# Second latent batch: page loads regrouped over three queues, and its scores moved ahead of two state-space steps

## The chip, the cores and the metric

The kernel runs on one core of one Trainium2 chip. The metric is the device time of one execution in microseconds (us); less is better. Engines: TensorE (PE), VectorE (DVE), ScalarE (ACT), GpSimd (POOL) and SyncE (SP), which only issues transfers.

## The reference

One inference step of a two-layer decoder trunk in float32, for a prompt of 256 tokens and for 8 requests of 4 new tokens with 1024 past positions in a paged cache. Layer 0 (dilated window attention and block-selected attention) and both expert mixers ("peer") are not touched by the change. Layer 1 has two branches whose outputs are joined by one output projection:

```
C: S5 state space: bu = B u; s = scan(a, bu); y = Re(C s) + D u; z = gelu(y); out = z * sigmoid(z W_glu + b)
D: latent attention, for each of 8 requests:
   c = 8 pages of the latent cache (128 positions x 128) and the new latents
   k_rope = 8 pages of rope keys (128 positions x 32) and the new ones
   s = (q_nope . rms(c W_uk) + q_rope . k_rope) / sqrt(96);  p = softmax(mask(s));  o = p (c W_uv)
```

The kernel computes D for the requests in absorbed form: queries times W_uk against the latents themselves, a scale for each key, and values taken from the latents before W_uv.

## The kernel before, in words

Each engine runs a program of its own in the order in which it is written; between engines there are only semaphores. There is no planner: the order of layer 1's end is written out by hand, once for TensorE and once for VectorE, with ScalarE's to match.

**Pages.** For each request b there are three tiles: `CKPT[b]` (latents turned, for the scores), a quarter of `KPP0` (rope keys, for the scores) and `CKPV[b]` (latents, for the values), each of 8 pages. A page is one DMA: `pages_of` reads the page's number into a register and issues the transfer (L449 and L450). Pages of `CKPT` and `CKPV` have 64 KB, those of `KPP0` 16 KB. SP, POOL and ACT each issue a part. The tiles share memory with others: `KPP0` holds the rope keys of requests 0 to 3 and then of 4 to 7, so those wait until the first scores are computed (`sd_scores` 1); `CKPV[6]` and `CKPV[7]` lie where `CKPV[0]` and `CKPV[1]` were, and wait for the first values (`pages_used` 4).

**Latent attention of the requests** goes in two batches, r = 0 and r = 1, of four requests: on TensorE `latent_scores(r)` waits for all latents and rope keys of its batch and then fills five banks, VectorE's `latent_scores(r)` scales and adds them and says `sd_scores`, ScalarE takes the exponentials, TensorE turns them (`latent_turn`), multiplies with the values (`latent_values`, which waits for `CKPV`), VectorE scales the result (`latent_out`), TensorE turns it (`latent_out_turn`), VectorE copies it (`latent_out_turned`).

**The state space of the prompt** goes in four quarters, g = 0 to 3: on VectorE `states_products(g)`, `states_scan(g)`, `states_turn_back(g)` (which says `quarter_ready`); on TensorE then `states_out(g)`; on VectorE `out_of_states(g)`. Behind quarter 3 come the gated unit, the output projection and the peer mixer of layer 1. SP issues the output weights `W_OUT1` when quarter 3 is turned back.

The two are interleaved. On TensorE: `latent_values(0)`, `states_out(0)`, `latent_out_turn(0)`, `states_out(1)`, `latent_scores(1)`, `states_out(2)`, `latent_turn(1)`, `latent_values(1)`, `states_out(3)`, `latent_out_turn(1)`. On VectorE: `latent_out_turned(0)`, products 2, out 1, scan 2, turn back 2, `latent_scores(1)`, products 3, scan 3, out 2, turn back 3, `latent_out(1)`, out 3.

In the profile L450 is a page load, L458 another load, L1864 and L1867 are VectorE's helpers for two operations, L2511 to L2518 are the products, L2524 the scan, L2530 to L2536 the turn back, L1870 `out_of_states`; on TensorE L1430 are the scores, L1447 the turn, L1459 the values, L773 (of `s_turned`, `s_states`), L1404 and L1406 are `states_out`.

Of the kernel before, what the change touches and what calls it, by code (L numbers as in the profile page):

```python
# [19 lines left out]
P = 128  # L20
# [7 lines left out]
PAGES = PAST // PAGE  # L28
# [11 lines left out]
DH, DN, DR = 8, 64, 32  # L40
# [99 lines left out]
def build(nc, I, O, stop=4):  # L140
    ctx = ExitStack()
    with ctx:
# [287 lines left out]
        KPP0 = r3.take(PAGES, P)  # L430
# [23 lines left out]
        def _(sp):  # L454
# [118 lines left out]
            if live(3):  # L573

                sp.wait_ge(sem("v_used"), NGR)
                load(GROW, I["grow"].partition_broadcast(P), "x_then_odd_loaded1")
                load(COS, I["cos"], "x_then_odd_loaded1")
                load(SIN, I["sin"], "x_then_odd_loaded1")
                load(W_UQ, I["mla_w_uq"], "const_then_w_uq_loaded")
                load(W_UK, I["mla_w_uk"], "tbls_then_odd_small_loaded")  # L580
                load(W_UV, I["mla_w_uv"], "tbls_then_odd_small_loaded")
                load(GQN, I["mla_g_qn"].partition_broadcast(P), "tbls_then_odd_small_loaded")
                load(GQR, I["mla_g_qr"].partition_broadcast(P), "tbls_then_odd_small_loaded")
                load(GKN, I["mla_g_kn"].partition_broadcast(P), "tbls_then_odd_small_loaded")
                load(GKNP, I["mla_g_kn_col"], "tbls_then_odd_small_loaded")
                sp.wait_ge(sem("x_updated"), 2)
                load(TBLD, I["tbld"], "tbls_then_odd_small_loaded")
                load(DSKIP, I["s5_d"], "tbls_then_odd_small_loaded")
                load(BGLU, I["s5_b_glu"], "tbls_then_odd_small_loaded")
                load(S0, I["state_c"], "tbls_then_odd_small_loaded")  # L590
                load(W_UKT, I["mla_w_ukt"], "tbls_then_odd_small_loaded")
                load(W_GLU, I["s5_w_glu"], "tbls_then_odd_small_loaded")
                sp.wait_ge(sem("s5_bt_ready"), 5)
                pages_of(sp, CKPT[4], I["pool_ckv"][:, :, 0:P], 4, "latents_loaded1")
                sp.wait_ge(sem("latents_ready"), 3)
                for t, rows, _ in TILES:
                    s = "prompt" if t < 2 else "sample"
                    a, b = (t * P, t * P + P) if t < 2 else (0, NS)
                    store(O[f"d_ckv_{s}"][a:b, :], Z2[0:rows, t, CQ:CQ + CKV])
                    store(O[f"d_kpe_{s}"][a:b, :], Z2[0:rows, t, CQ + CKV:])  # L600

                for b in (0, 1):
                    pages_of(sp, KPP0[DR * b:DR * b + DR], I["pool_kpe"], b, "latents_loaded0")

                sp.wait_ge(sem("ut_ready"), 4)
                load(TBLDN, I["tbldn"], "tbl0_then_tbldn_loaded")
                pages_of(sp, CKPT[5], I["pool_ckv"][:, :, 0:P], 5, "latents_loaded1")
                sp.wait_ge(sem("qct_ready"), 10)
                for b in (0, 1):
                    pages_of(sp, CKPT[b], I["pool_ckv"][:, :, 0:P], b, "latents_loaded0")  # L610

                sp.wait_ge(sem("qg_ready"), 1)
                for b in (0, 1, 2):
                    pages_of(sp, CKPV[b], I["pool_ckv"][:, :, P:2 * P], b, "values_loaded0")

                sp.wait_ge(sem("sd_scores"), 1)
                pages_of(sp, KPP0[0:DR], I["pool_kpe"], 4, "latents_loaded1")
                pages_of(sp, CKPT[7], I["pool_ckv"][:, :, 0:P], 7, "latents_loaded1")
                pages_of(sp, CKPV[5], I["pool_ckv"][:, :, P:2 * P], 5, "values_loaded1")

                sp.wait_ge(sem("pages_used"), 4)
                for b in (6, 7):
                    pages_of(sp, CKPV[b], I["pool_ckv"][:, :, P:2 * P], b, "values_loaded1")
                sp.wait_ge(sem("samples_ready"), 1)
                sp.wait_ge(sem("quarter_ready"), 5)
                sp.wait_ge(sem("sd_scores"), 2)
                sp.wait_ge(sem("bu_ready"), 36)
                for n in range(2):
                    load(W_OUT1[n], I["od_w_out"][:, :, 512 * n:512 * n + 512], f"w_in0_then_out_loaded{n + 1}")
                for k, n in enumerate(("c_re", "c_im")):  # L630
                    store(O[f"{n}_prompt"], LASTP[:, k, :])
                    store(O[f"{n}_sample"], LASTS[:, k, :, :])
# [17 lines left out]
        def _(pool):  # L650
# [74 lines left out]
            if live(3):  # L725

                pool.wait_ge(sem("latents_ready"), 3)
                for b in (2, 3):
                    pages_of(pool, KPP0[DR * b:DR * b + DR], I["pool_kpe"], b, "latents_loaded_by_pool0")

                pool.wait_ge(sem("qct_ready"), 10)
                for b in (2, 3):
                    pages_of(pool, CKPT[b], I["pool_ckv"][:, :, 0:P], b, "latents_loaded_by_pool0")
                sample_states()

                pool.wait_ge(sem("sd_scores"), 1)
                pages_of(pool, CKPV[3], I["pool_ckv"][:, :, P:2 * P], 3, "values_loaded_by_pool0")
                pages_of(pool, KPP0[2 * DR:3 * DR], I["pool_kpe"], 6, "latents_loaded_by_pool1")
                pages_of(pool, CKPT[6], I["pool_ckv"][:, :, 0:P], 6, "latents_loaded_by_pool1")
                pages_of(pool, CKPV[4], I["pool_ckv"][:, :, P:2 * P], 4, "values_loaded_by_pool1")  # L740
            if live(4):
                peer(1)

# [2 lines left out]
        def _(pe):  # L746
# [526 lines left out]
            def odd():  # L1273
# [144 lines left out]
                def latent_scores(r):  # L1418
                    if r == 0:
                        pe.wait_ge(sem("qabs_ready"), 1)  # L1420
                    pe.wait_ge(sem(f"latents_loaded{r}"), 16 * (4 + 2 * r) * PAGES)
                    pe.wait_ge(sem(f"latents_loaded_by_pool{r}"), 16 * (4 - 2 * r) * PAGES)
                    for lat in (True, False):
                        for c in range(2):
                            bank = to_dve()
# [50 lines left out]
                latent_values(0)  # L1476
                states_out(0)
                latent_out_turn(0)
                states_out(1)
                latent_scores(1)  # L1480
                states_out(2)
                latent_turn(1)
                latent_values(1)
                states_out(3)
                latent_out_turn(1)
# [23 lines left out]
        def _(act):  # L1509
# [205 lines left out]
            def odd():  # L1715
# [89 lines left out]
                latent_turn(0)  # L1805
                states_in(3)
                act.wait_ge(sem("pages_loaded"), 16)
                for b in (5, 7):
                    pages_of(act, KPP0[DR * (b - 4):DR * (b - 3)], I["pool_kpe"], b, "latents_loaded1")
                latent_exp(1)  # L1810
                latent_turn(1)
                for m in range(4):
# [23 lines left out]
        def _(dve):  # L1836
# [566 lines left out]
            def odd():  # L2403
# [210 lines left out]
                states_turn_back(1)  # L2614
                out_of_states(0)
                latent_out_turned(0)
                states_products(2)
                out_of_states(1)
                states_scan(2)
                states_turn_back(2)  # L2620
                latent_scores(1)
                states_products(3)
                states_scan(3)
                out_of_states(2)
# [188 lines left out]
```

## Time and profile before

| | us |
|---|---|
| median of 3 runs | 2317.46 (2311.55 to 2320.6) |
| the profiled execution | 2311.55 |
| its span, first to last instruction | 2309.6 |
| TensorE busy | 2008.9 (87%) |
| VectorE busy | 1149.0 (50%) |
| ScalarE busy | 649.3 (28%) |
| GpSimd busy | 992.2 (43%) |
| mean granted clock of TensorE | 0.940 of 2.4 GHz |

The profiled execution is the fastest of the three; 1.95 us of its time lie outside the span. A busy share is an average over all stages. What a change in one stage is worth has to be read from the order of time in that stage, so the timelines of the engines are the views to look at. The granted clock has two levels, 1.0 (2.4 GHz) and 0.50 (1.2 GHz); a number between is a mixture within its stretch.

### The profile page before, as it was taken

Reading aid. Unit: us, or ns where it says so; the run is one execution under the profiler, and the core shown is the slowest. Engines: PE = TensorE matmul, PEld = TensorE weight load, DVE = VectorE, ACT = ScalarE, POOL = GpSimd, SP = SyncE. Lnnn points to the kernel's source line nnn. Section 1 sums busy time; section 2 is a strip of 40 time slices with the busy share of each in tenths; the row PEclk is TensorE's granted clock in tenths of the full one; section 3 lists DMA queues with packets and bytes.
Section 4 is the critical chain, followed back from the end, with each engine's and each line's share of the span. In section 5 each row is a group of like instructions: output and inputs, shape, how many; then the busy total and the mean of one; then the engine's idle time right before and its main releaser. Section 6 shows DMA issues by size and latency. Waiting matters only on the chain.

```text
span 2309.6 us, 38589 instructions
## 1 busy us (share of the span) xinstructions
PE 2008.9 (87%) x14393; PEld 1485.6 (64%) x14393; DVE 1149.0 (50%) x3460; ACT 649.3 (28%) x984; POOL 992.2 (43%) x862
## 2 busy tenths in 40 slices
PE   8789899999998668888888789999999986777777
PEld 4554899999997323333357447999999973223332
DVE  2554699623333532477555825996233333233333
ACT  1332344555552000111124113445455520000000
POOL 0111468840003666666613404688400036666665
PEclk9899999999999898999997789999999999888888
DMA  6474434555556999999942334354555569999998
GB/s 238 156 278 139 156 111 158 161 160 168 165 165 222 348 359 386 362 355 376 347 160 62 87 117 156 106 160 155 165 164 165 164 220 360 359 358 360 370 358 320
DMA packets 180491, 529.91 MB, mean 229 GB/s; under 512 B 22066, under 2 KB 49874, under 8 KB 180050
## 3 DMA queue, kind: packets, MB, share of 16 engines
q0 software_dynamic: 86912, 310.29, 36.7%
q1 hardware_dynamic: 92626, 216.90, 28.5%
q8 instruction: 115, 1.88, 0.3%
q14 instruction: 70, 0.57, 0.1%
q10 hardware_dynamic: 768, 0.26, 0.0%
HBM read 524.69 MB, written 2.69 MB: 228 GB/s over the span
## 4 chain that ended last, share of the span: by engine, by line
PE 67%; DVE 9%; another core or an unknown queue 8%; POOL 5%; issue 5%; DMA 3%; ACT 2%; SPq 1%; DVEq 0%; ACTq 0%
PE bank L954 11%; PE bank L956 10%; PE bank L955 10%; PE bank L1018 8%; PE bank L773 8%; PE bank L994 4%; POOL u_low L711 3%; PE bank L1096 2%; PE bank L1036 2%; DVE i_one_hot L2189 2%; POOL v_slot L720 1%; DMA v_slot<-in_peer_v,v_rows 1%; PE bank L983 1%; PE bank L1246 1%
## 5 line engine op out<-in xcount | busy, mean ns | idle before, releaser
L720 POOL DMA_INDIRECT v_slot<-in_peer_v,v_rows x417 | 393.0, 943 | 683.4 <-PE bank L956 441.1
L954 PE MATMUL bank<-h_parts,u_high 128*128 128x288 f32 x2048 | 607.2, 296 | 8.0 <-POOL u_low L711 6.4
L955 PE MATMUL bank<-h_parts,u_high 128*128 128x288 f32 x2048 | 604.4, 295 | 0.0
L956 PE MATMUL bank<-h_parts,u_low 128*128 128x288 f32 x2048 | 602.8, 294 | 0.0
L954 PEld LDWEIGHTS bank<-h_parts,u_high 128*128 128x128 f32 x2048 | 384.1, 188 | 11.8 <-POOL u_low L711 9.8
L956 PEld LDWEIGHTS bank<-h_parts,u_low 128*128 128x128 f32 x2048 | 385.8, 188 | 0.0
L955 PEld LDWEIGHTS bank<-h_parts,u_high 128*128 128x128 f32 x2048 | 384.6, 188 | 0.0
L1595 ACT CAST u_high<-u_slot 128x1024 fp32r<-128x1024 f32 x256 | 268.8, 1050 | 400.7 <-PE bank L956 242.4
L711 POOL TENSOR_TENSOR u_low<-u_slot,u_high 128x1024 fp32r<-128x1024 f32 x120 | 321.3, 2687 | 93.5 <-ACT u_high L1595 93.4
L1018 PE MATMUL bank<-v_slot,weight_columns 128*32 128x512 f32 x1412 | 286.1, 700 | 55.6 <-issue 27.5
L2169 DVE TENSOR_TENSOR u_low<-u_slot,u_high 128x1024 fp32r<-128x1024 f32 x136 | 166.7, 1226 | 277.7 <-ACT u_high L1595 277.7
L1018 PE MATMUL bank<-v_slot_of_columns,weight_columns 128*32 128x512 f32 x636 | 238.0, 656 | 66.7 <-DVE weight_columns L2196 55.1
L2182 DVE TENSOR_SCALAR i_one_hot<-bank,keep 128x512 f32<-128x512 f32 x144 | 108.0, 751 | 326.9 <-remote 204.3
L2189 DVE SCALAR_TENSOR_TENSOR i_one_hot<-keep,i_pairs,bank 128x128 f32<-128x128 f32 x576 | 165.5, 344 | 122.3 <-PE bank L994 66.4
L994 PE MATMUL bank<-hidden_rows,i_one_hot 128*128 128x128 f32 x1152 | 165.5, 287 | 27.4 <-DVE i_one_hot L2182 16.8
L1625 ACT ACTIVATE hidden_rows<-bank 128x288 f32<-128x288 f32 x256 | 181.1, 707 | 10.3 <-PE bank L956 10.3
L994 PEld LDWEIGHTS bank<-hidden_rows,i_one_hot 128*128 128x128 f32 x1152 | 147.2, 196 | 55.1 <-issue 32.2
L720 POOL DMA_INDIRECT v_slot_of_columns<-in_peer_v,v_rows x159 | 149.9, 943 | 71.4 <-issue 44.5
L1018 PEld LDWEIGHTS bank<-v_slot,weight_columns 128*32 128x32 f32 x1412 | 53.7, 118 | 158.0 <-issue 154.6
L706 POOL TENSOR_TENSOR w_q_low<-w_q,w_q_high 128x1024 fp32r<-128x1024 f32 x24 | 57.2, 2392 | 172.5 <-ACT w_q_high L1605 172.5
L1018 PEld LDWEIGHTS bank<-v_slot_of_columns,weight_columns 128*32 128x32 f32 x636 | 41.0, 113 | 137.0 <-issue 69.6
L1691 ACT ACTIVATE key_squared<-bank 128x512 f32<-128x512 f32 x64 | 38.2, 597 | 300.0 <-PE bank L1036 235.8
(402 smaller groups left out, 2413.8 us busy)
## 6 DMA issues: line engine op xcount, KB each, us to landing
u_slot<-in_peer_ut SPq DMA_DIRECT2D x256, 512.0 KB, 3.5
w_q<-in_peer_w_q SPq DMA_DIRECT2D x8, 2048.0 KB, 13.6
region<-in_cache_a_kt SPq DMA_DIRECT2D x8, 960.0 KB, 12.7
region<-in_cache_a_v SPq DMA_DIRECT2D x8, 960.0 KB, 11.5
v_slot<-in_peer_v,v_rows POOLq DMA_INDIRECT x417
region<-in_ev_w_in SPq DMA_DIRECT2D x3, 2048.0 KB, 15.8
region<-in_pool_kv POOLq DMA_DIRECT2D x40, 128.0 KB, 5.2
ckv_t_norm<-in_pool_ckv SPq DMA_DIRECT2D x64, 64.0 KB
```

The costliest lines, as they stand in the source:

```text
L711: pool.tensor_tensor(ULOW[e % 4], US[e % 4], UHIGH[high_slot(e)].bitcast(F32), ALU.subtract).then_inc(sem("u_split_by_pool"), 1)
L720: pool.indirect_dma_start(out=VS[l][slot], out_offset=None, in_=v_rows, in_offset=bass.IndirectOffsetOnAxis(ap=IDX[:, at:at + 1], axis=0)) ...
L773: ins = pe.matmul(out, lhsT, rhs, start=(n == 0), stop=(n == len(pairs) - 1))
L954: pe.matmul(bank, uh, HR[:, 0, c, :], start=(c == 0), stop=False)
L955: pe.matmul(bank, uh, HR[:, 1, c, :], start=False, stop=False)
L956: ins = pe.matmul(bank, ul, HR[:, 0, c, :], start=False, stop=(c == KC - 1))
L994: ins = pe.matmul(out, OH1[:, q % 2, i, :], HID[:, :, hidden_column(t), :], start=True, stop=True)
L1018: ins = pe.matmul(banks[6 - 2 * kind + h][32 * i:32 * i + 32, :], WZ[:, 4 * (q % 4) + i, 31 - j:63 - j], slots[i][:, 512 * h:512 * h + 512 ...
L1595: act.copy(UHIGH[high_slot(e)], US[e % 4]).then_inc(sem("u_high"), 1)
L1625: act.activation(HID[:, e // ROWS, :, e % ROWS], banks[4 + e % 4][:, 0:NT], ACT.Gelu_apprx_tanh).then_inc(sem("gelu_done"), 1)
L2169: dve.tensor_tensor(ULOW[e % 4], US[e % 4], UHIGH[high_slot(e)].bitcast(F32), ALU.subtract).then_inc(sem("u_split_by_dve"), 1)
L2189: step(dve.scalar_tensor_tensor(out=OH1[:, q % 2, i, :], in0=iota, scalar=I2T[:, t:t + 1], in1=banks[2 + q % 2][:, i * P:i * P + P], op0=A ...
```

## The change

It does four things. The page loads of the second batch are dealt out anew: `CKPT[4]` and `CKPT[5]` are no longer issued early by SP; `CKPT[4]` comes late in SP's queue, `CKPT[5]` goes to ACT, the rope keys of request 5 go to SP and those of 7 to POOL, and `CKPT[7]` is split between SP and POOL. Within SP and POOL the values of some requests now stand ahead of latents. The small mask `TBLDN` is issued after the latents of requests 0 and 1. TensorE's wait counts follow the new split. And `latent_scores(1)` is computed before `states_out(1)` on TensorE and before `states_products(2)` on VectorE, with `latent_turn(1)` and `out_of_states(1)` each moved by one place.

```diff
@@ SP
                 load(W_GLU, I["s5_w_glu"], "tbls_then_odd_small_loaded")
-                sp.wait_ge(sem("s5_bt_ready"), 5)
-                pages_of(sp, CKPT[4], I["pool_ckv"][:, :, 0:P], 4, "latents_loaded1")
                 sp.wait_ge(sem("latents_ready"), 3)
...
                     pages_of(sp, KPP0[DR * b:DR * b + DR], I["pool_kpe"], b, "latents_loaded0")
 
-                sp.wait_ge(sem("ut_ready"), 4)
-                load(TBLDN, I["tbldn"], "tbl0_then_tbldn_loaded")
-                pages_of(sp, CKPT[5], I["pool_ckv"][:, :, 0:P], 5, "latents_loaded1")
                 sp.wait_ge(sem("qct_ready"), 10)
                 for b in (0, 1):
                     pages_of(sp, CKPT[b], I["pool_ckv"][:, :, 0:P], b, "latents_loaded0")
+                load(TBLDN, I["tbldn"], "tbl0_then_tbldn_loaded")
 
                 sp.wait_ge(sem("qg_ready"), 1)
                 for b in (0, 1, 2):
                     pages_of(sp, CKPV[b], I["pool_ckv"][:, :, P:2 * P], b, "values_loaded0")
 
                 sp.wait_ge(sem("sd_scores"), 1)
-                pages_of(sp, KPP0[0:DR], I["pool_kpe"], 4, "latents_loaded1")
-                pages_of(sp, CKPT[7], I["pool_ckv"][:, :, 0:P], 7, "latents_loaded1")
+                for b in (4, 5):
+                    pages_of(sp, KPP0[DR * (b - 4):DR * (b - 3)], I["pool_kpe"], b, "latents_loaded1")
                 pages_of(sp, CKPV[5], I["pool_ckv"][:, :, P:2 * P], 5, "values_loaded1")
 
                 sp.wait_ge(sem("pages_used"), 4)
-                for b in (6, 7):
-                    pages_of(sp, CKPV[b], I["pool_ckv"][:, :, P:2 * P], b, "values_loaded1")
+                pages_of(sp, CKPV[6], I["pool_ckv"][:, :, P:2 * P], 6, "values_loaded1")
+
+                pages_of(sp, CKPT[4], I["pool_ckv"][:, :, 0:P], 4, "latents_loaded1")
+                pages_of(sp, CKPT[7][:, 0:4], I["pool_ckv"][:, :, 0:P], 7, "latents_loaded1", 0, 4)
+                pages_of(sp, CKPV[7], I["pool_ckv"][:, :, P:2 * P], 7, "values_loaded1")
@@ GpSimd
                 pages_of(pool, CKPV[3], I["pool_ckv"][:, :, P:2 * P], 3, "values_loaded_by_pool0")
-                pages_of(pool, KPP0[2 * DR:3 * DR], I["pool_kpe"], 6, "latents_loaded_by_pool1")
+                for b in (6, 7):
+                    pages_of(pool, KPP0[DR * (b - 4):DR * (b - 3)], I["pool_kpe"], b, "latents_loaded_by_pool1")
+                pages_of(pool, CKPV[4], I["pool_ckv"][:, :, P:2 * P], 4, "values_loaded_by_pool1")
+
                 pages_of(pool, CKPT[6], I["pool_ckv"][:, :, 0:P], 6, "latents_loaded_by_pool1")
-                pages_of(pool, CKPV[4], I["pool_ckv"][:, :, P:2 * P], 4, "values_loaded_by_pool1")
+                pages_of(pool, CKPT[7][:, 4:8], I["pool_ckv"][:, :, 0:P], 7, "latents_loaded_by_pool1", 4, 4)
@@ TensorE
-                    pe.wait_ge(sem(f"latents_loaded{r}"), 16 * (4 + 2 * r) * PAGES)
-                    pe.wait_ge(sem(f"latents_loaded_by_pool{r}"), 16 * (4 - 2 * r) * PAGES)
+                    pe.wait_ge(sem(f"latents_loaded{r}"), 16 * (4 * PAGES + 4 * r))
+                    pe.wait_ge(sem(f"latents_loaded_by_pool{r}"), 16 * (4 * PAGES - 4 * r))
...
                 latent_out_turn(0)
+                latent_scores(1)
                 states_out(1)
-                latent_scores(1)
+                latent_turn(1)
                 states_out(2)
-                latent_turn(1)
                 latent_values(1)
@@ ScalarE
-                for b in (5, 7):
-                    pages_of(act, KPP0[DR * (b - 4):DR * (b - 3)], I["pool_kpe"], b, "latents_loaded1")
+                pages_of(act, CKPT[5], I["pool_ckv"][:, :, 0:P], 5, "latents_loaded1")
@@ VectorE
                 latent_out_turned(0)
+                latent_scores(1)
                 states_products(2)
+                states_scan(2)
                 out_of_states(1)
-                states_scan(2)
                 states_turn_back(2)
-                latent_scores(1)
                 states_products(3)
```

## Rows read from the trace of the kernel before

**Rows 1.** The page: the chain of work that ended last, by engine.

```profile
PE 67%; DVE 9%; another core or an unknown queue 8%; POOL 5%; issue 5%; DMA 3%; ACT 2%; SPq 1%; DVEq 0%; ACTq 0%
```

**Rows 2.** Timeline of VectorE: start, duration, instruction, count, idle before it.

```profile
1280.14 0.15 DVE L1867 TENSOR_SCALAR region<-region 128x1 f32<-128x1 f32 x1
...
1305.65 0.69 DVE L2511 TENSOR_TENSOR s_turned<-s_turns,s_states 128x512 f32<-128x512 f32 x1 [0.24 <-DVE mla_sample_ct L2598]
...
1311.51 0.48 DVE L1870 SCALAR_TENSOR_TENSOR s_out<-s_in,s_skip,bank 128x256 f32<-128x256 f32 x1 [1.91 <-PE bank L1406]
...
1314.89 0.69 DVE L2530 TENSOR_TENSOR s_turned<-s_turns,s_tmp 128x512 f32<-128x512 f32 x1
...
1319.14 1.52 DVE L1864 TENSOR_TENSOR mla_sample_scores<-key_scale,bank 128x512 f32<-128x512 f32 x2
...
1325.42 0.69 DVE L2511 TENSOR_TENSOR s_turned<-s_turns,s_states 128x512 f32<-128x512 f32 x1
...
1329.41 2.63 DVE L2524 TENSOR_TENSOR_SCAN s_tmp<-s_par,s_turned 128x128 f32<-128x128 f32 x8
1332.08 0.48 DVE L1870 SCALAR_TENSOR_TENSOR s_out<-s_in,s_skip,bank 128x256 f32<-128x256 f32 x1
1332.81 0.69 DVE L2530 TENSOR_TENSOR s_turned<-s_turns,s_tmp 128x512 f32<-128x512 f32 x1 [0.25 <-DVE s_out L1870]
...
1341.13 0.48 DVE L1870 SCALAR_TENSOR_TENSOR s_out<-s_in,s_skip,bank 128x256 f32<-128x256 f32 x1 [3.42 <-PE bank L1406]
```

**Rows 3.** Timeline of SP's queue; last, ns of one page issue (min/median/max).

```profile
1184.99 8.06 SPq L450 DMA_DIRECT2D ckv_t_pages<-in_pool_ckv  x8
...
1219.42 0.42 SPq L458 DMA_DIRECT2D mask_new<-in_tbldn  x1
...
1286.62 7.95 SPq L450 DMA_DIRECT2D ring<-in_pool_kpe  x8
...
1304.52 26.31 SPq L450 DMA_DIRECT2D ckv_pages<-in_pool_ckv  x24
1337.16 1.31 SPq L458 DMA_DIRECT2D w_out<-in_od_w_out  x2
...
L450 SPq DMA_DIRECT2D ckv_pages<-in_pool_ckv x48: 337/338/607, 1259.3 to 1330.5; - x48
```

**Rows 4.** Timeline of POOL: first and last of 32 page loads.

```profile
1281.58 0.57 POOL L450 DMA_DIRECT2D ckv_pages<-in_pool_ckv  x1 [3.56 <-issue]
...
1317.59 0.53 POOL L450 DMA_DIRECT2D ckv_pages<-in_pool_ckv  x1 [0.62 <-issue]
```

**Rows 5.** Timeline of ACT: its page loads.

```profile
1291.18 16.04 ACTq L450 DMA_DIRECT2D ring<-in_pool_kpe  x16
```

**Rows 6.** Timeline of TensorE.

```profile
1271.61 3.46 PE L1430 MATMUL bank<-ckv_t_pages,ring 128*32 128x512 f32 x16
1274.99 1.92 PE L1430 MATMUL bank<-ring,q_rope 32*32 32x512 f32 x16
...
1304.08 0.64 PE L773 MATMUL bank<-s_turned,s_c 128*32 128x128 f32 x2 [3.40 <-DVEq L1861]
...
1332.46 3.64 PE L1459 MATMUL bank<-ckv_pages,mla_sample_probs_t 128*32 128x128 f32 x64 [1.71 <-DMA ckv_pages<-in_pool_ckv]
...
1336.92 0.38 PE L773 MATMUL bank<-s_turned,s_c 128*32 128x128 f32 x2 [0.42 <-DVEq L1861]
```

**Rows 7.** Stretches: length, PE, PEld, DVE, ACT, POOL busy; PEclk, DMA share, GB/s.

```profile
1272.60:1273.60 1.00, 1.00 (x12) 0.26 (x8) 0.00 (x0) 0.00 (x0) 0.92 (x3) 0.50 0.22 66
...
1308.00:1312.00 4.00, 4.00 (x27) 2.00 (x27) 2.04 (x4) 0.00 (x0) 1.79 (x4) 0.50 0.40 119
...
1332.00:1336.00 4.00, 3.54 (x64) 2.89 (x64) 3.68 (x8) 2.20 (x4) 0.00 (x0) 0.50 0.02 5
1336.00:1340.00 4.00, 3.58 (x46) 2.06 (x42) 1.39 (x6) 0.00 (x0) 0.00 (x0) 0.98 0.32 79
```

**Rows 8.** All page loads (L450), from issue to landing.

```profile
DMA to landing us min/median/max: 1.5/1.9/3.0
```

## The prediction

> **What bounds the kernel now.** I read the page first: TensorE carries 67% of the chain that ended last, VectorE 9% [rows 1]. That is an average over stages, so it doesn't say what a change inside layer 1 is worth. The change touches only the stretch in which the state-space scan and the second batch of latent attention (`latent_scores(1)`, requests 4 to 7) are interleaved, about 1280 to 1342 us of the span. For that I read the timeline of VectorE, then of TensorE, then the three queues that issue page loads.
>
> On VectorE nearly everything from 1305.65 to 1337 us is back to back: products of quarter 2, scan and turn back of quarter 2, the second scores, then the same three for quarter 3 [rows 2]. It stands still once, 1.91 us ahead of `out_of_states(1)` at 1311.51, for TensorE's `states_out(1)`, which started only at 1304.08 and ran 7.4 us, with the clock at 0.50 [rows 2, 6, 7]. After quarter 3 one wait of 3.42 us stands for `states_out(3)` [rows 2]; then come the gated unit and the output projection. So here VectorE sets the pace, with no slack: whatever holds it up holds up the end.
>
> **Page loads are limited by issue.** Each page of the latent pool is a DMA of its own, with a register load ahead of it. On SP, 40 pages (8 + 8 + 24) lie between 1286.62 and 1330.83: 39 gaps in 43.9 us, the last issue itself taking 0.34, so 1.125 us a page [rows 3]. On POOL 32 pages start from 1281.58 to 1317.59: 31 gaps, 1.16 us a page [rows 4]. ACT issues 16 in 16.04 us, 1.0 each [rows 5]. A page lands 1.9 us after its issue (median, 1.5 to 3.0) [rows 8]; the last SP page of before, started at 1330.5, let TensorE go on at 1332.46 [rows 6]: 2.0 us. The DMA engines are 0.40 busy in such a stretch [rows 7], so it's the count of pages in a queue that matters, not bytes (the row of 8 rope keys and the row of 24 value pages, four times as large, differ little: 7.95 - 0.34 over 7 gaps is 1.09 a page, 26.31 - 0.34 over 23 is 1.13).
>
> In before, the pages that the second scores need were ready at about 1310.2: POOL's `CKPT[6]` ends 8 pages ahead of its last, 1317.59 - 8 x 1.16 = 1308.3, plus 1.9 [rows 4, 8]. VectorE wanted the scores only at 1319.14 [rows 2]. The eight pages of `CKPT[4]` (1184.99) and those of `CKPT[5]` (behind 1219.42) had gone long before, while SP had nothing else to do [rows 3].
>
> **The change, part by part.**
>
> 1. Early part of SP. `CKPT[4]` and `CKPT[5]`, 16 pages, leave it. Both lay in gaps: behind the first (ended at 1193.05) SP waits for `latents_ready`, behind the second for `qct_ready`, and with either gone it only waits longer. 0. `TBLDN` goes behind the first latent pages; its issue of 0.42 us [rows 3] pushes the values by that. VectorE needs it ahead of the first scores, which TensorE starts at 1271.61 [rows 6], and it now stands 24 pages ahead of 1286.62, near 1259.6: 0. The values of batch 0 end with POOL's `CKPV[3]`, which stays first in its queue: 0.
>
> 2. SP after `sd_scores` 1. SP gets there at 1286.62 + 0.42 = 1287.04, not at 1280.3, since it's still issuing values. In its queue then: rope keys of requests 4 and 5 (16 pages), `CKPV[5]` (8), a wait for `pages_used` 4 (set by the first values, for which SP's own pages were through by 1286.6; SP gets there at 1287.04 + 24 x 1.125 = 1314: 0), `CKPV[6]` (8), `CKPT[4]` (8), half of `CKPT[7]` (4), and last `CKPV[7]` (8). The second scores need all up to that half: page 44 of the queue. It starts at 1287.04 + 43 x 1.125 = 1335.4, and lands at **1337.4**. In before the last SP page that the scores needed was number 16.
>
> 3. POOL: `CKPV[3]` (8), rope keys 6 and 7 (16), `CKPV[4]` (8), `CKPT[6]` (8), half of `CKPT[7]` (4), so also 44: 1281.58 + 43 x 1.16 = 1331.5, landed at 1333.4. Late as well, but SP is later. ACT issues 8 pages in place of 16, done near 1299; its next work, the exponentials, waits for the scores anyway: 0.
>
> 4. The order on TensorE and VectorE. `latent_scores(1)` comes before `states_out(1)` and before `states_products(2)`. Both engines work in order. TensorE is through with `latent_out_turn(0)` near 1300.7 and VectorE with `latent_out_turned(0)` at 1305.41 [rows 2]; both then stand at the second scores until T = 1337.4. Queued behind it on TensorE are `states_out(1)` and the turn, on VectorE the whole of quarters 2 and 3. If the pages were there by 1305, this part alone would gain at most the 1.91 us wait at `out_of_states(1)`, since VectorE would come to it a whole scores (6.3 us) later; the rest of its work stays the same.
>
> 5. From T on. In batch 0 TensorE started the scores at 1271.61 and VectorE's last operation of them ended at 1280.29: 8.7 us, of which the first 3.4 were at the low clock already (0.50, the rope matmuls behind them start at 1274.99) [rows 2, 6, 7]. After 34 us of standing still I expect TensorE low for longer: at 1304.08, after 3.4 us idle, it was still at 0.50 in 1308 to 1312 [rows 6, 7]. If the rope matmuls (1.92 us) and the short ones also run at half clock, that is 1.9 and an estimated 0.5 more, 11.1. Ends 8.7 and 11.1; I take 11.0, by the row of 1304. The Trainium skill ("TensorE: Matmul & The Clock Gate", "What's actually happening") says that the throttled clock is the default and activity releases it; the trace agrees with its 0.50 behind idle time, and by it too the scores would start slow.
>
> 6. What VectorE still has to do behind the scores, from the rows: products 3.98, scan 2.67, out 0.73, turn back 4.25, and for quarter 3 the same 3.98, 2.67, 0.73, 4.25: 23.3 us [rows 2]. `states_out(1)` is done by then. `states_out(2)` can start when quarter 2 is turned back and before its last copies, T + 11.0 + 3.98 + 2.67 + 0.73 + 3.8 = T + 22.2, and takes 7.4 at the low clock: T + 29.6, where VectorE asks at T + 11.0 + 3.98 + 2.67 + 0.73 + 4.25 + 3.98 + 2.67 = T + 29.3. So 0.3 more, and quarter 3 ends at T + 34.6. `states_out(3)` then goes as in before.
>
> **The sum.** Quarter 3 ends at 1337.4 + 34.6 = 1372.0, in before at 1332.81 + 4.25 = 1337.1: **+34.9 us**. Cross-check by VectorE's own terms: a wait of 32.0 (1305.4 to 1337.4) plus scores that take 11.0 instead of 6.3 behind it (+4.7), plus 0.3, less the 1.91 wait that is gone: 35.1. Behind that everything hangs on quarter 3 as before: the output weights are issued when it's done (1337.16 [rows 3]), so they move along, and peer layer 1 starts from them. I see nothing downstream with an absolute date that could absorb it. The profiled execution took 2311.55 (span 2309.6), so it becomes 2346.5; the median of the runs, 2317.46, becomes **2352**.
>
> The Trainium skill ("DMA: Bandwidth & Descriptors", "Rules for kernel authors") says to issue a DMA early and wait for it late, which speaks against this change, as it moves two early loads behind values that aren't wanted yet; the trace agrees in that the first of them was issued at 1184.99, in a gap of its queue, and held up nothing [rows 3].
>
> **Bounds.** SP's pace: between 1.105 (its first and last end over 40) and 1.14 with all three queues at work: T from 1336.6 to 1338.1. Scores 8.7 to 11.1. Tail: `states_out(3)` took 4.2 us, 1336.92 to 1341.13, at 0.98 [rows 2, 6, 7]; low it would take the 7.4 of `states_out(1)` (3.2 more), and for TensorE's work behind it I allow as much again. So +31 to +42.
>
> **Rivals.**
>
> - A: the clock stays low through the tail. TensorE idles several microseconds between the turn and `states_out(2)`. Before, it was at 0.50 still in 1332 to 1336 and at 0.98 only behind that [rows 7], and here it restarts 12 us before `states_out(3)`. Then +38 to +42. Against: the values took their 3.64 us at 0.50 in before too [rows 6, 7], so only the last matmuls pay.
> - B, not slower: the pages come as fast as the issue instruction itself. Alone it takes 0.34 us on SP [rows 3]; the rest of the 1.125 goes with the register load ahead of it. If that time vanished where the queue waits less, page 44 would start at 1287.04 + 43 x 0.34 = 1301.7 and T = 1303.7; quarter 3 would end at 1303.7 + 34.6 = 1338.3, about as now, or with scores at 8.7, which go out of the way before VectorE asks, up to 1.9 us sooner: 2310 to 2313. It decides from about 0.3 us a page down. Against: every row of page loads on SP, 8.06 us for 8 at 1184.99 with no other queue at work as well as the later ones, shows 1.1 [rows 3].
> - C: 44 transfers in a queue don't overlap, each waiting for the last to land (2 us). T = 1287.0 + 88 = 1375, +72. Against: 1.125 a page with 1.9 to land [rows 3, 8].
> - D: the change doesn't bind, as another, later wait covered the second scores. In before VectorE went through them without waiting for pages, and its chain leads to the end without slack; I find no cover.
>
> **Chances.** The forecast (+31 to +38, 2343 to 2359): 0.80. A: 0.13. B: 0.03. C: 0.01. D: 0.02. The rest something I don't see. Range: from +31 on the lower run to +42 on the upper, 2341 to 2363. What this kernel's measurement can tell from no change is about 0.5%, 11.6 us. Faster by more than that: even with every page there the gain is 1.9 us, so 0.01. Within: B and D, 0.04. Slower: 0.95.
>
> **What would show it.** VectorE idle from about 1305.4 to 1339.5 ahead of the second scores; TensorE idle from 1300.7 to about 1337.4, released by a page load; SP's 44th page behind `sd_scores` 1 starting near 1335; no 1.91 us wait at `out_of_states(1)`; `states_out(2)` at 0.50. Wrong if SP's pages go at under 1.0 us each, if the second scores begin before 1325, or if later stages come out more than 5 us shorter or longer.

## The result, and the profile after

The changed kernel takes 2356.27 us (median of 4 runs, 2351.66 to 2359.11) against 2319.03 of the kernel before: 1.61% slower, ratio 1.0161 with a 95% interval of 1.0126 to 1.0196. Measured once more beside later experiments it was 1.0169 (1.0152 to 1.0186). The span of its profiled execution is 2353.6 us.

VectorE after the copy of the first batch's result (L2599; line numbers are one higher than before on VectorE and two higher on TensorE), start, duration and idle before:

```profile
1307.32 0.29 DVE L2599 COPY mla_sample_ct<-bank 128x128 f32<-128x128 f32 x1 [0.24 <-DVE s_out L1871]
1342.92 0.69 DVE L1865 TENSOR_TENSOR mla_sample_scores<-key_scale,bank 128x512 f32<-128x512 f32 x1 [35.31 <-PE bank L1432]
...
1349.53 0.15 DVE L1868 TENSOR_SCALAR region<-region 128x1 f32<-128x1 f32 x1
1349.83 0.69 DVE L2512 TENSOR_TENSOR s_turned<-s_turns,s_states 128x512 f32<-128x512 f32 x1
...
1356.48 0.48 DVE L1871 SCALAR_TENSOR_TENSOR s_out<-s_in,s_skip,bank 128x256 f32<-128x256 f32 x1
...
1368.58 0.48 DVE L1871 SCALAR_TENSOR_TENSOR s_out<-s_in,s_skip,bank 128x256 f32<-128x256 f32 x1 [0.50 <-PE bank L1408]
...
1373.66 0.16 DVE L2591 RECIPROCAL region<-region 128x1 f32<-128x1 f32 x1
...
1379.28 0.48 DVE L1871 SCALAR_TENSOR_TENSOR s_out<-s_in,s_skip,bank 128x256 f32<-128x256 f32 x1 [5.07 <-PE bank L1408]
1380.01 0.29 DVE L2599 COPY mla_sample_ct<-bank 128x128 f32<-128x128 f32 x1 [0.24 <-DVE s_out L1871]
1389.09 0.43 DVE L2632 TENSOR_TENSOR out_t<-glu_in,glu_gate 128x256 f32<-128x256 f32 x1 [8.79 <-ACTq L1822]
```

These answer to [rows 2]. Where VectorE went straight on from 1305.65 it now stands for 35.31 us; the 1.91 us wait at `out_of_states(1)` is gone (1356.48 has none), 0.50 has come at `out_of_states(2)`, and the wait for `states_out(3)` is 5.07 where it was 3.42. Behind the scores the chain is what it was.

SP's queue in the changed kernel, to be held against [rows 3]:

```profile
1291.25 16.94 SPq L450 DMA_DIRECT2D ring<-in_pool_kpe  x16
1308.96 17.37 SPq L450 DMA_DIRECT2D ckv_pages<-in_pool_ckv  x16
1327.09 12.43 SPq L450 DMA_DIRECT2D ckv_t_pages<-in_pool_ckv  x12
1340.29 8.43 SPq L450 DMA_DIRECT2D ckv_pages<-in_pool_ckv  x8
```

TensorE, against [rows 6]:

```profile
1340.92 3.53 PE L1432 MATMUL bank<-ckv_t_pages,ring 128*32 128x512 f32 x16 [34.50 <-DMA ckv_t_pages<-in_pool_ckv]
1344.38 1.92 PE L1432 MATMUL bank<-ring,q_rope 32*32 32x512 f32 x16
...
1361.15 0.64 PE L775 MATMUL bank<-s_turned,s_c 128*32 128x128 f32 x2 [8.72 <-DVEq L1862]
```

Three stretches with the granted clock, against [rows 7]:

```profile
1344.00:1348.00 4.00, 4.00 (x40) 1.65 (x36) 2.63 (x6) 0.00 (x0) 0.00 (x0) 0.97 0.21 57
...
1376.00:1380.00 4.00, 4.00 (x21) 2.16 (x20) 0.48 (x1) 0.05 (x1) 0.00 (x0) 0.50 1.02 389
1380.00:1384.00 4.00, 4.00 (x15) 2.99 (x14) 0.29 (x1) 0.40 (x1) 0.00 (x0) 0.78 1.05 391
```

The last of the 12 latent pages is SP's 44th behind the first scores; it starts at 1327.09 + 12.43 - 0.34 = 1339.18, and TensorE goes on at 1340.92, released by it. The chain of work that ended last now leads through that queue: SP has 4% of the whole chain where it had 1% [rows 1].

**One number for the stage.** The profiled executions of these kernels reach this stage at times up to 10.7 us apart, so I compare the time from VectorE's copy of the first batch's result (`mla_sample_ct`) to its first `out_t` operation (the product with the gate, first output of the gated unit), which spans all that the change touches behind the first batch. In the kernel before:

```profile
1305.12 0.29 DVE L2598 COPY mla_sample_ct<-bank 128x128 f32<-128x128 f32 x1 [0.24 <-DVE s_out L1870]
...
1349.69 0.43 DVE L2631 TENSOR_TENSOR out_t<-glu_in,glu_gate 128x256 f32<-128x256 f32 x1 [7.54 <-ACTq L1821]
```

Before it is 1349.69 - 1305.12 = 44.6 us, after 1389.09 - 1307.32 = 81.8: +37.2, as much as the medians show (2356.27 - 2319.03 = 37.2; the interval of the ratio allows 29 to 45). The second profile of the changed kernel gives 82.5. By "on the scale of before" I mean a time less the distance between the two copies; for the changed kernel that is 1307.32 - 1305.12 = 2.2 us.

The table has one profile for each row: T, from the copy to TensorE's start of the second scores; VectorE's two waits in the tail, for `states_out(3)` and for the gated unit; the stage; and the ratio of the times with its interval.

| kernel | T | tail waits | stage | ratio |
|---|---|---|---|---|
| before | 5.3 | 3.42, 7.54 | 44.6 | |
| after | 33.6 | 5.07, 8.79 | 81.8 | 1.0161 (1.0126 to 1.0196) |
| after_again | 34.6 | 5.24, 8.63 | 82.5 | 1.0169 (1.0152 to 1.0186) |
| queues_only | 31.9 | 6.38, 9.53 | 70.8 | 1.0116 (1.0080 to 1.0151) |
| order_only | 5.4 | 3.27, 7.54 | 51.1 | 1.0029 (1.0007 to 1.0050) |
| latents_first | 19.2 | 3.27, 7.54 | 64.7 | 1.0095 (1.0071 to 1.0118) |
| fixed_numbers | 6.7 | 5.09, 8.77 | 54.8 | 1.0040 (1.0014 to 1.0066) |
| early_again | 28.8 | 4.79, 9.13 | 77.3 | 1.0151 (1.0134 to 1.0168) |
| eight_more | 42.4 | 3.27, 7.54 | 88.6 | 1.0205 (1.0188 to 1.0222) |
| numbers_ahead | -3.4 | 5.93, 9.49 | 47.3 | 1.0000 (0.9986 to 1.0014) |
| after_filled | 32.0 | 6.44, 8.83 | 81.9 | 1.0148 (1.0120 to 1.0175) |
| ahead_filled | -3.3 | 6.44, 9.48 | 47.3 | 1.0004 (0.9987 to 1.0022) |
| after_filled_twice | 32.5 | 3.27, 7.54 | 77.7 | 1.0138 (1.0109 to 1.0167) |
| ahead_filled_twice | -3.4 | 3.27, 7.54 | 42.2 | 0.9999 (0.9984 to 1.0015) |

### The profile page after: what moved, and what is told of

Same layout as the page of the kernel before. It is cut to its first block, busy times and chain, and to the rows that moved or that the text cites. A ratio compares the mean times of both kernels' runs of the same rounds, so it can differ in the third digit from the quotient of the medians.

```text
span 2353.6 us, 38589 instructions
## 1 busy us (share of the span) xinstructions
PE 2024.6 (86%) x14393; PEld 1494.9 (64%) x14393; DVE 1157.0 (49%) x3460; ACT 650.8 (28%) x984; POOL 998.6 (42%) x874
## 4 chain that ended last, share of the span: by engine, by line
PE 62%; another core or an unknown queue 8%; POOL 8%; issue 7%; DVE 6%; SPq 4%; DMA 3%; ACT 2%; DVEq 0%; ACTq 0%; POOLq 0%
PE bank L956 10%; PE bank L958 10%; PE bank L957 10%; PE bank L775 7%; PE bank L1020 6%; POOL u_low L710 3%; PE bank L996 3%; POOL v_slot L719 3%; PE bank L1038 2%; PE bank L1098 2%; SPq L449 2%; SPq L450 2%; POOL v_slot_of_columns L719 1%; DMA v_slot<-in_peer_v,v_rows 1%
## 5 line engine op out<-in xcount | busy, mean ns | idle before, releaser
L1020 PE MATMUL bank<-v_slot,weight_columns 128*32 128x512 f32 x1412 | 265.6, 670 | 54.5 <-DMA v_slot<-in_peer_v,v_rows 28.7
L1020 PE MATMUL bank<-v_slot_of_columns,weight_columns 128*32 128x512 f32 x636 | 245.5, 690 | 63.9 <-DVE weight_columns L2197 42.1
L996 PE MATMUL bank<-hidden_rows,i_one_hot 128*128 128x128 f32 x1152 | 175.2, 296 | 28.4 <-DVE i_one_hot L2183 13.5
L996 PEld LDWEIGHTS bank<-hidden_rows,i_one_hot 128*128 128x128 f32 x1152 | 154.4, 205 | 57.5 <-issue 33.9
## 6 DMA issues: line engine op xcount, KB each, us to landing
w_q<-in_peer_w_q SPq DMA_DIRECT2D x8, 2048.0 KB, 14.6
```

The costliest lines, as they stand in the source:

```text
L996: ins = pe.matmul(out, OH1[:, q % 2, i, :], HID[:, :, hidden_column(t), :], start=True, stop=True)
L1020: ins = pe.matmul(banks[6 - 2 * kind + h][32 * i:32 * i + 32, :], WZ[:, 4 * (q % 4) + i, 31 - j:63 - j], slots[i][:, 512 * h:512 * h + 512 ...
```

## The experiments

**Which half costs: the queues or the order of computation?** `queues_only` has the new page loads and undoes the order:

```diff
                 latent_out_turn(0)
-                latent_scores(1)
                 states_out(1)
-                latent_turn(1)
+                latent_scores(1)
                 states_out(2)
+                latent_turn(1)
```

(and VectorE likewise). Expected:

> The new division and order of the page loads, with the old order of computation on TensorE and VectorE. My theory: the second scores can't start before SP's 44th page lands (about 1338.7 on the time scale of before), whichever order the engines have; VectorE now asks at 1319, so it stands about 20 us instead of 35. Quarter 3 then ends at 1338.7 + 8.7 (scores) + 3.98 + 2.67 + 0.73 + 4.25 (quarter 3) = 1359.0 instead of 1337.1: 22 us slower than before. Rival 1, the order of computation is what costs: no slower than before. Rival 2, late pages cost the same in any order: 37 us slower.

Measured 1.16% slower, 27 us (interval 19 to 35); in the stage +26.3. The row of the scores on TensorE's timeline:

```profile
1343.51 3.64 PE L1432 MATMUL bank<-ckv_t_pages,ring 128*32 128x512 f32 x16 [25.09 <-DMA ckv_t_pages<-in_pool_ckv]
```

T is nearly as late as in the changed kernel (31.9 against 33.6 and 34.6), but products, scan and turn back of quarter 2 (some 14 us) now lie ahead of it. The 22 of the theory is 21 at the end of quarter 3, and 5 more come in the tail (6.38 and 9.53 in place of 3.42 and 7.54). Both rivals fall.

`order_only` has before's page loads and the new order. Expected:

> The old page loads, with the new order of computation. My theory: the pages are there at about 1310.2, VectorE asks at 1305.4; scores said at 1310.2 + 8.7 = 1318.9, quarter 3 ends 23.8 later at 1342.7 instead of 1337.1: 5 to 6 us slower than before. Rival, the order costs most of it by itself: 30 us or more slower. Rival, the order alone is a gain (no wait at out_of_states(1)): 2 us faster.

The timelines of TensorE (first row) and VectorE (second):

```profile
1320.39 3.64 PE L1430 MATMUL bank<-ckv_t_pages,ring 128*32 128x512 f32 x16 [10.03 <-DMA ring<-in_pool_kpe]
...
1322.38 0.69 DVE L1864 TENSOR_TENSOR mla_sample_scores<-key_scale,bank 128x512 f32<-128x512 f32 x1 [7.05 <-PE bank L1430]
```

VectorE waits 7.05 us for the first bank of the scores; +6.5 in the stage, 0.29% slower. The theory of 5 to 6 us holds, and both rivals fall. So of the 37 us the order alone costs 6.5 and the queues alone 26.3; together they cost 4.4 more than the sum. Counted to the end of quarter 3, ahead of the tail, it is 6.6, 21.3 and together 34.3, so 6.4 more than the sum. The order takes away the cover that the late pages still had: VectorE stands 35.31 us in the changed kernel and 19.46 in `queues_only`, and the difference is quarter 2 and the later T.

**Does the place in the queue matter?** `latents_first` is the changed kernel with the latents ahead of the values:

```diff
                     pages_of(sp, KPP0[DR * (b - 4):DR * (b - 3)], I["pool_kpe"], b, "latents_loaded1")
+                pages_of(sp, CKPT[4], I["pool_ckv"][:, :, 0:P], 4, "latents_loaded1")
+                pages_of(sp, CKPT[7][:, 0:4], I["pool_ckv"][:, :, 0:P], 7, "latents_loaded1", 0, 4)
                 pages_of(sp, CKPV[5], I["pool_ckv"][:, :, P:2 * P], 5, "values_loaded1")
...
-                pages_of(sp, CKPT[4], I["pool_ckv"][:, :, 0:P], 4, "latents_loaded1")
-                pages_of(sp, CKPT[7][:, 0:4], I["pool_ckv"][:, :, 0:P], 7, "latents_loaded1", 0, 4)
```

(on GpSimd `CKPV[4]` goes behind `CKPT[6]` and `CKPT[7]` in the same way.) Expected:

> The changed kernel, with the latents of the second batch ahead of its values in the queues of SP and POOL; nothing else. My theory: the second scores need SP's page 28 (about 1289 + 27 x 1.115 + 1.9 = 1321) and POOL's page 36 (1281.6 + 35 x 1.16 + 1.9 = 1324.1), so they start some 14.6 us sooner than in the changed kernel (1338.7 on the scale of before): 22 to 23 us slower than before, and TensorE released by a page of POOL. Rival, the place in a queue doesn't matter since the DMA engines are shared: 37 us slower as the changed kernel.

T fell from 33.6 to 19.2, 14.4 us, and the kernel is 0.95% or 22 us slower than before. The theory's 14.6 and 22 to 23 hold. TensorE started at 1329.08, 2.2 us behind the start of POOL's 36th page (1326.89), where SP's 28th had gone out at 1322.05: the POOL page decides, as the theory says.

**What makes a page cost 1.1 us?** `fixed_numbers` leaves out the look-up of the page numbers of the second batch and takes page n for page n:

```diff
                 at = b * PAGES + first + j
+                if name in ("latents_loaded1", "latents_loaded_by_pool1", "values_loaded1", "values_loaded_by_pool1"):
+                    queue.dma_start(dst[:, j, :], src[at:at + 1, :, :].rearrange("a p n -> (a p) n")).then_inc(sem(name), 16)
+                    continue
```

Expected:

> The changed kernel, but the second batch takes page n of the pool for page n of the table, with no number read into a register: it leaves out the look-up, the bytes moved are the same. If the register load is what makes a page cost 1.1 us on SP, SP's pages come every 0.47 us (as its plain loads do) and SP's 44th lands near 1311; POOL's then binds, between 1307 (if its pages come every 0.55) and 1333.4 (if they stay at 1.16): 10 to 32 us slower than before. Rival, the transfers or the queue themselves set 1.1 us a page: no difference to the changed kernel, 37 us slower than before.

The timeline of SP's queue:

```profile
1296.46 7.48 SPq L450 DMA_DIRECT2D ring<-in_pool_kpe  x16
1303.98 8.70 SPq L450 DMA_DIRECT2D ckv_pages<-in_pool_ckv  x16
1312.72 5.67 SPq L450 DMA_DIRECT2D ckv_t_pages<-in_pool_ckv  x12
```

From the first start to the last of the 16 rope pages it is (7.48 - 0.34) / 15 = 0.48 us a page, where it was (16.94 - 0.34) / 15 = 1.11; on POOL the last 12 took 6.40 us, 0.53 each, against 1.16. The bytes are the same, the kernel is only 0.40% (9 us) slower than before, at the lower edge of what was expected. So more than half of a page's time goes with the look-up, on both queues, and the rival falls. This run takes away the register load and the address taken from a register together; `numbers_ahead`, below, tells them apart.

**How the two queues share.** `after_again` is the changed kernel, run beside the next three. `early_again` gives SP its two early loads back and ACT none; `eight_more` moves eight rope-key pages from POOL to SP:

```diff
+                sp.wait_ge(sem("s5_bt_ready"), 5)
+                pages_of(sp, CKPT[4], I["pool_ckv"][:, :, 0:P], 4, "latents_loaded1")
                 sp.wait_ge(sem("latents_ready"), 3)
...
+                sp.wait_ge(sem("ut_ready"), 4)
+                pages_of(sp, CKPT[5], I["pool_ckv"][:, :, 0:P], 5, "latents_loaded1")
                 sp.wait_ge(sem("qct_ready"), 10)
```

```diff
-                for b in (4, 5):
+                for b in (4, 5, 7):
                     pages_of(sp, KPP0[DR * (b - 4):DR * (b - 3)], I["pool_kpe"], b, "latents_loaded1")
...
-                for b in (6, 7):
+                for b in (6,):
                     pages_of(pool, KPP0[DR * (b - 4):DR * (b - 3)], I["pool_kpe"], b, "latents_loaded_by_pool1")
```

> The changed kernel once more, as the mark for the runs beside it: 37 us slower than before, TensorE standing 34 to 35 us ahead of the second scores.

> The changed kernel with CKPT[4] and CKPT[5] issued early by SP again, as in before, and none on ACT. SP's last needed page is then number 36 in place of 44, eight pages or 9 us sooner (about 1330 on the scale of before); POOL's stays number 44, landed at about 1333.5 to 1334. My theory: TensorE is released by POOL's page instead, 5 us sooner than in the changed kernel: 32 us slower than before. Rival 1, only SP's queue counts: 9 us sooner, 28 us slower than before. Rival 2, the early loads had cost something in the gaps of SP's queue: no better than the changed kernel, 37 us.

> The changed kernel with the eight rope-key pages of request 7 moved from POOL to SP: the same pages in all, SP's last needed one is number 52. My theory: 1.115 us for each page that stands ahead in the slower queue, so TensorE starts the second scores 8.9 us later than in the changed kernel: 46 us slower than before. Rival, the DMA engines set the time and the split doesn't matter: 37 us. Second rival, small 16 KB pages cost less than the large ones (a quarter): 2 us more than the changed kernel, 39.

`early_again`: T 28.8, 4.8 to 5.7 us less than the two profiles of the changed kernel, and 4.2 us less in the times (1.0151 against 1.0169; the intervals overlap, so it is the traces that show it). POOL's last page was issued at 1337.96, and TensorE started at 1340.28; SP's last needed one had gone out at 1333.93, four microseconds before. So taking eight pages off SP is worth only the 5 us by which POOL was ahead of SP, and both rivals (9 us and nothing) fall. `eight_more`: T 42.4, 7.8 to 8.8 more; by the times 8.3 us (0.36%). SP's queue in `eight_more`:

```profile
1299.10 25.99 SPq L450 DMA_DIRECT2D ring<-in_pool_kpe  x24
1326.17 17.04 SPq L450 DMA_DIRECT2D ckv_pages<-in_pool_ckv  x16
1343.97 12.76 SPq L450 DMA_DIRECT2D ckv_t_pages<-in_pool_ckv  x12
```

24 pages of 16 KB took 25.99 us, 16 of 64 KB 17.04: from start to start 1.12 and 1.11 each. Both of its rivals fall.

**Is the new order worth anything once the pages are there?** `numbers_ahead` computes everything. It has before's early loads, the new order, and reads 16 page numbers each on SP and POOL while they wait for `qct_ready`; the loads of requests 3, 4, 6 and 7 that stand ahead of the second scores on these two queues then take the number from its register. The rope keys of request 7 go from ACT to SP.

```diff
+        def numbers_of(queue, b):
+            return [queue.value_load(pages[0:1, b * PAGES + j:b * PAGES + j + 1], min_val=0, max_val=I["pool_kpe"].shape[0] - 1) for j in range(PAGES)]
...
+                read4, read7 = numbers_of(sp, 4), numbers_of(sp, 7)
                 sp.wait_ge(sem("qct_ready"), 10)
...
+                read3, read6 = numbers_of(pool, 3), numbers_of(pool, 6)
                 pool.wait_ge(sem("qct_ready"), 10)
```

> Before's early loads and the new order of computation, with the page numbers of requests 3, 4, 6 and 7 read into registers while SP and POOL wait for qct_ready, so that the issues behind the first scores go at about 0.5 us on SP and 0.6 on POOL; the rope keys of request 7 go to SP, those of 5 stay on ACT. All is computed. My theory: the last pages land near 1301, before VectorE asks at 1305.4, the scores are on TensorE in its gap, and what is left is the gain of the order, the 1.9 us wait at out_of_states(1): 0 to 2 us faster than before, which the times can't tell from none, but the trace can. Rival, the order of computation costs something by itself (clock, banks): 3 us or more slower.

The timelines of SP's queue, of TensorE and of VectorE:

```profile
1288.99 7.91 SPq L454 DMA_DIRECT2D ring<-in_pool_kpe  x16
1297.08 4.41 SPq L454 DMA_DIRECT2D ckv_t_pages<-in_pool_ckv  x8
...
1305.61 3.44 PE L1437 MATMUL bank<-ckv_t_pages,ring 128*32 128x512 f32 x16 [1.26 <-DMA ring<-in_pool_kpe]
...
1309.56 1.52 DVE L1871 TENSOR_TENSOR mla_sample_scores<-key_scale,bank 128x512 f32<-128x512 f32 x2 [0.24 <-DVE mla_sample_ct L2605]
```

SP's pages, addressed from registers, come every 0.50 us (16 KB) and 0.58 (64 KB). So it's the register load ahead of each transfer that made up the rest of the 1.1, not the address in a register. TensorE has the scores under way 3.4 us before the copy, and VectorE doesn't wait. Quarter 3 ends at 1338.99 + 0.16, 30.1 us after the copy, where before it is 1336.86 + 0.16 and 31.9: the order gains 1.8 us. But the tail's waits grew by 2.5 and 1.95 us, so the stage is 2.7 us longer, and the times show no difference. The theory was right to the end of quarter 3 and missed the tail; the rival (3 us or more slower through clock or banks) comes near by the stage, and the times can't tell the two apart.

**What takes it back.** In before the granted clock was up again when `states_out(3)` began and stayed there (0.98 in 1336 to 1340 [rows 7]). In the changed kernel it began at the high clock too, with 0.41 us for its first pair of matmuls:

```profile
1373.24 0.41 PE L775 MATMUL bank<-s_turned,s_c 128*32 128x128 f32 x2 [1.12 <-DVEq L1862]
```

but the clock fell while it ran: 0.50 in 1376 to 1380. `numbers_ahead` does the same. In both, TensorE idles 8.7 to 8.9 us ahead of `states_out(2)`. `after_filled` and `ahead_filled` put idle matmuls there:

```diff
                 def states_out(g):
-                    pe.wait_ge(sem("quarter_ready"), g + 1)
                     bank = to_dve()
+                    if g == 2:
+                        for _ in range(28):
+                            pe.matmul(bank[:, 0:P], ident, ident, start=True, stop=True)
+                    pe.wait_ge(sem("quarter_ready"), g + 1)
```

> The changed kernel with 28 idle matmuls (identity by identity, 128 columns, into the bank that states_out(2) then overwrites) between latent_turn(1) and states_out(2), where TensorE stood still 8.7 us. In the changed kernel's trace states_out(3) and the first of the gated unit ran at 0.50 and 0.78, and the waits of VectorE behind them were 1.65 and 1.25 us longer than before. My theory: that is what the idle time costs by way of the clock; with the fill states_out(2), states_out(3) and the gated unit run at the high clock, VectorE's waits are back at 3.4 and 7.5 and the 0.5 us at out_of_states(2) is gone: 3 us less than the changed kernel, 34 us slower than before. Rival, the waits have another cause (the output weights loading at the same time): no change.

> The kernel with page numbers read ahead and the new order, with the same 28 idle matmuls. There the clock took back 2.5 + 1.95 us in the tail, of which the order had gained 1.7 before. My theory: with the fill the tail is as in before and what is left is the gain, 2 us faster than before (0.1%), at the edge of what five rounds can tell. Rival: as numbers_ahead, no difference.

Both theories missed: stages of 81.9 and 47.3, tail waits no shorter, as both rivals say. TensorE's timeline in `ahead_filled`, where `states_out(2)` and `states_out(3)` begin, shows why:

```profile
1324.90 0.41 PE L780 MATMUL bank<-s_turned,s_c 128*32 128x128 f32 x2 [2.61 <-DVEq L1871]
1336.63 0.60 PE L780 MATMUL bank<-s_turned,s_c 128*32 128x128 f32 x2 [5.26 <-DVEq L1871]
```

`states_out(2)` did run at the high clock and ended sooner; that opened a gap of 5.26 us ahead of `states_out(3)`, behind which the clock was low (0.60 us for a pair that took 0.41 before it). In `after_filled` gaps of 2.47 and 2.37 us were left, and the clock fell while `states_out(2)` ran. So both gaps were filled, with 36 and 20 matmuls in place of 28 and none:

> The changed kernel with 36 idle matmuls ahead of states_out(2) and 20 ahead of states_out(3). With 28 ahead of the first alone, a gap of 2.5 us stayed ahead of each, the clock was at 0.50 from about 1370, and the tail was as slow as before the fill. My theory: with both gaps nearly closed states_out(2), states_out(3) and the gated unit run at the high clock, VectorE's waits are 3.3 and 7.5 us: 3 to 4 us less than the changed kernel, 34 us slower than before. Rival, idle time isn't what holds the clock down there: waits of 5 to 6.4 and 8.8 us, as without the fill.

> The kernel with page numbers read ahead and the new order, with the same two fills (gaps of 8.9 and 5.3 us). My theory: VectorE's waits in the tail are 3.3 and 7.5 us in place of 6.44 and 9.48, and the 0.5 us at out_of_states(2) is gone: from the copy of the first batch's result to the first output of the gated unit 42.5 us in place of 44.6 in before; 2 us faster than before, 0.1%, which the times can just about not tell. Rival: the clock stays low, 47 us there, no difference in the times.

Stretches of `ahead_filled_twice`, columns as in [rows 7]:

```profile
1332.00:1336.00 4.00, 3.74 (x84) 3.31 (x77) 3.72 (x11) 0.44 (x1) 0.00 (x0) 1.00 0.00 0
1336.00:1340.00 4.00, 3.77 (x33) 3.23 (x31) 3.64 (x9) 0.00 (x0) 0.00 (x0) 1.00 0.00 0
1340.00:1344.00 4.00, 4.00 (x40) 2.47 (x39) 0.61 (x2) 0.00 (x0) 0.00 (x0) 1.00 0.71 236
```

The clock stays at 1.00 and the waits are 3.27 and 7.54 in both kernels, with the DMA engines 0.71 busy in the last of these stretches. So it is the clock, and not the transfers beside it, that makes the waits longer, and the rival of `after_filled` falls here. The changed kernel's stage is 77.7, 4.1 us less than without fill, of which 3.1 lie in the tail waits and the rest in an earlier T; the intervals of the times overlap. The other's is 42.2: 2.4 us less than before, the shortest of all. Its times can't show that (0.9999, 0.9984 to 1.0015; 0.1% is asked). It isn't shown to beat the kernel before.

Idle time alone doesn't decide it, though. Three kernels without fill, `order_only`, `latents_first` and `eight_more`, idle the same 8.71 us ahead of `states_out(2)` and yet have the short waits. TensorE and VectorE in `latents_first`:

```profile
1349.74 0.63 PE L773 MATMUL bank<-s_turned,s_c 128*32 128x128 f32 x2 [8.71 <-DVEq L1860]
...
1366.06 0.48 DVE L1869 SCALAR_TENSOR_TENSOR s_out<-s_in,s_skip,bank 128x256 f32<-128x256 f32 x1 [3.27 <-PE bank L1406]
...
1374.61 0.43 DVE L2630 TENSOR_TENSOR out_t<-glu_in,glu_gate 128x256 f32<-128x256 f32 x1 [7.54 <-ACTq L1820]
```

Nor does the gap ahead of `states_out(3)`: it is 1.12 us in the changed kernel and 2.18 in `eight_more`. The runs show that the clock holds when both gaps are filled; what decides whether it falls when they aren't stays open.

## Why the prediction came out as it did

By its own steps:

- **Early part of SP costs nothing: held.** On the scale of before SP came to its first rope page of the second batch at 1287.05 without the early loads (`latents_first`) and at 1286.73 with them (`order_only`).
- **SP's 44th page decides, T at 1337.4: held within 1.3 us.** On before's scale T was 1340.92 - 2.2 = 1338.7. The pace was 1.115 us a page (1.125 forecast); the queue began 2 us later than forecast on that scale, which the page loads ahead of it don't explain: with the same ones it began at 1287.05 in `latents_first`.
- **POOL as the second bound, its last page 4 us ahead of SP's: held**, 5 us by `early_again`.
- **Only waiting, no gain from the order beyond 1.9 us: held.** `numbers_ahead` gains 1.8 to the end of quarter 3.
- **Scores from T in 11.0 us: too long.** They took 8.76 (1340.92 to 1349.68), as in batch 0. The rope matmuls ran at the high clock (1.92 us, 0.97 in 1344 to 1348); the row from 1304 that I had gone by stayed low for longer. I overpriced this term by 2.2 us. How soon the clock comes back varies: the same scores behind an idle TensorE took 9.2 us in `latents_first`, 9.4 in `order_only` and 9.9 in `eight_more`, so 8.76 is at the lower end.
- **23.3 + 0.3 behind the scores: held**, 23.8 (1349.83 to 1373.66).
- **`states_out(3)` goes as in before: missed.** The clock fell to 0.50 while it ran, and was 0.78 in the stretch in which the gated unit began: 1.65 + 1.25 = 2.9 us. This was the mechanism of rival A, a little smaller than its price of +3 to +7 on top. The kernels with both gaps filled show that it is the clock; `order_only`, `latents_first` and `eight_more`, with the same order and no fill, that it doesn't come with every schedule.
- **The sum.** +34.9 forecast, +37.2 measured: +1.3 for T, -2.2 for the scores, +0.2 for the work behind, +2.9 for the tail make 37.1. That the forecast came within 2.3 us is in part luck: the scores priced too high and the tail priced at nothing nearly cancel.

Rival B had the mechanism of a page right (the register load is more than half of the 1.1 us, `fixed_numbers` and `numbers_ahead`), but nothing in the change takes it away. Rival C (transfers one after the other, T at 1375) and D (another wait that covers the scores, so no change) fall with VectorE's 35.31 us ahead of the scores.

The rule of the Trainium skill ("DMA: Bandwidth & Descriptors", "Rules for kernel authors"), to issue early and wait late, agrees with these runs: with the eight pages of each of two tiles issued early again (`early_again`) T was about 5 us sooner.

## What to carry to other kernels

Count the issues that stand ahead of the one that somebody waits for, and multiply by the pace of that queue's rows; with small pages that alone gave the date of arrival within 1.3 us. Moving a consumer earlier in an engine's order gained here no more than the wait that it removed (1.8 us with the pages there) and gave up the cover that lay ahead of it (some 14 us of VectorE's work), so ask first when its data land. When TensorE is left idle ahead of a short chain that others wait for, price that chain at the low clock too: here it went either way.

## What the runs showed of the hardware

- A page load with its number read from memory costs SP's queue 1.10 to 1.16 us from start to start in the changed kernel, with a number known beforehand 0.48 to 0.58 (`fixed_numbers`, `numbers_ahead`); on POOL 1.16 and 0.53. 16 KB and 64 KB pages cost the same to issue with the load (1.12 and 1.11 in `eight_more`) and nearly the same without it (0.50 and 0.58 in `numbers_ahead`).
- Making one chain of TensorE faster can leave a gap behind which the next runs at the low clock: in `ahead_filled` quarter 3 ended 0.45 us sooner than in `numbers_ahead`, and the wait for `states_out(3)` was 0.51 us longer, behind a gap of 5.26 us.
- With the same order and the same 8.7 to 8.9 us of idle TensorE, the clock fell during `states_out(3)` in five profiles (waits of 4.79 to 5.93 us) and stayed up in three (3.27).
